# Transformer block on one core: reordering the chunk-inverse step of the gated DeltaNet pass

**Profiler page.** The page is one execution under the profiler, slowest core; times in us unless marked ns, Lnnn a source line. Parts: engine busy times, 40 slices in busy tenths (PEclk is TensorE's granted clock), DMA queues, the critical chain, the costliest instruction groups (busy, mean ns, idle before and its releaser), DMA issues.

```text
span 2501.4 us, 41863 instructions
## 1 busy us (share of the span) xinstructions
PE 2224.0 (89%) x13920; PEld 1552.4 (62%) x13921; DVE 1482.6 (59%) x3775; ACT 695.3 (28%) x1701; POOL 386.4 (15%) x383
## 2 busy tenths in 40 slices
PE   7978888887888748999999775999999999999997
PEld 6867777776777647666666343555555555555554
DVE  2677676776767787998999915333333333333332
ACT  2322313133241323221232120322222222222322
POOL 0001000000100000000000001333333333333332
PEclk9988898988989878999999877999999999999998
DMA  5001000010100322221111226694667773799543
GB/s 185 20 9 37 27 10 29 9 37 1 37 28 9 95 84 71 76 77 65 45 59 48 75 90 262 239 383 161 262 263 302 304 279 116 309 411 378 212 181 123
DMA packets 120280, 338.14 MB, mean 135 GB/s; under 512 B 41640, under 2 KB 56104, under 8 KB 103792
## 3 DMA queue, kind: packets, MB, share of 16 engines
q1 hardware_dynamic: 94896, 278.05, 29.3%
q0 software_dynamic: 25280, 58.79, 6.9%
HBM read 293.75 MB, written 66.06 MB: 144 GB/s over the span
## 4 chain that ended last, share of the span: by engine, by line
PE 69%; DVE 20%; issue 5%; DMA 3%; ACT 2%; SPq 1%; POOL 0%; DVEq 0%; POOLq 0%; ACTq 0%
PE bank L2037 22%; PE bank L2049 11%; PE bank L1367 7%; PE bank L1402 7%; PE bank L431 6%; DVE conv_out L1558 4%; DVE base_blocks L979 3%; DVE base_update L976 3%; DVE qkv L900 2%; PE bank L2024 2%; PE bank L486 2%; PE bank L2045 2%; DMA expert_w<-in_w_up 1%; PE bank L444 1%; PE bank L1432 1%
## 5 line engine op out<-in xcount | busy, mean ns | idle before, releaser
L2037 PE MATMUL bank<-expert_w,gathered_T 128*64 128x256 f32 x4992 | 573.4, 382 | 11.7 <-issue 5.6
L2037 PEld LDWEIGHTS bank<-expert_w,gathered_T 128*64 128x64 f32 x4992 | 353.9, 137 | 230.0 <-issue 61.1
L431 PE MATMUL bank<-hT,mixer_weights 128*128 128x256 f32 x1536 | 355.7, 392 | 0.0
L431 PEld LDWEIGHTS bank<-hT,mixer_weights 128*128 128x128 f32 x1536 | 299.0, 197 | 43.1
L2049 PE MATMUL bank<-expert_w,hidden_T 128*64 128x512 f32 x1248 | 298.2, 598 | 0.0
L2162 DVE COPY gate_rows<-bank 128x128 f32<-128x128 f32 x156 | 45.5, 292 | 312.3 <-ACT sigmoid_gate L2099 312.3
L1367 PE MATMUL bank<-hT,mixer_weights 128*128 128x256 f32 x896 | 197.4, 382 | 0.8 <-ACT hT L1455 0.7
L1558 DVE SCALAR_TENSOR_TENSOR conv_out<-glu,dw_taps,conv_out 128x256 f32<-128x256 f32 x480 | 192.6, 477 | 0.0
L1367 PEld LDWEIGHTS bank<-hT,mixer_weights 128*128 128x128 f32 x896 | 171.3, 191 | 25.2 <-ACT hT L1455 1.6
L1558 DVE SCALAR_TENSOR_TENSOR conv_out<-qkv,dw_taps,conv_out 128x256 f32<-128x256 f32 x420 | 168.9, 478 | 0.0
L2243 POOL DMA_INDIRECT out<-normed_sums,entries_store x78 | 79.6, 1021 | 548.9 <-DVE normed_sums L2157 539.4
(11 more groups left out here) (308 smaller groups left out, 3202.1 us busy)
## 6 DMA issues: line engine op xcount, KB each, us to landing
expert_w<-in_w_gate SPq DMA_DIRECT2D x64, 1024.0 KB
expert_w<-in_w_up SPq DMA_DIRECT2D x64, 1024.0 KB
expert_w<-in_w_down SPq DMA_DIRECT2D x64, 1024.0 KB, 14.7
x_group<-in_x SPq DMA_DIRECT2D x16, 1024.0 KB, 5.5
residual<-in_x SPq DMA_DIRECT2D x8, 1024.0 KB, 9.3
x_rows<-x_mixed SPq DMA_DIRECT2D x8, 1024.0 KB, 5.1
h_rows<-h_ffn SPq DMA_DIRECT2D x8, 1024.0 KB, 7.4
mixer_weights<-in_w_in SPq DMA_DIRECT2D x3, 2048.0 KB, 18.4
```

The source lines that it names most:

```text
L431: ins = eng.matmul(dst[:, (q // 2) * G_TOK:(q // 2 + 1) * G_TOK], w_sb[:, k, c * P:(c + 1) * P], hT[:, k, :], start=(k == 0), stop=(k == K ...
L2037: ins = eng.matmul(bGU[part][q * TOK:(q + 1) * TOK, 0:2 * COLS], xT[:, c, j * TOK:(j + 1) * TOK], wgu[half][:, :, k, at:at + COLS], start= ...
```

**Starting point.**

| | before |
|---|---|
| median of 3 runs | 2508.86 us (2507.51 to 2509.16) |
| the profiled execution, its own time | 2503.5 us |
| span of its profile | 2501.4 us |
| mean granted TensorE clock | 0.934 |
| TensorE matmul busy | 2224.0 us (89%) |
| VectorE busy | 1482.6 us (59%) |
| ScalarE busy | 695.3 us (28%) |
| GpSimd busy | 386.4 us (15%) |

**Computes.**

```python
def chunked_gated_delta_rule(q, k, v, g, beta):      # 4 heads x 128, chunks of rows
    ...
    a_mat = jnp.where(strict, bc[..., :, None] * jnp.einsum('bhncd,bhnsd->bhncs', kc, kc) * decay, 0.0)
    rhs = jnp.concatenate([bc[..., None] * vc, (bc * jnp.exp(gc))[..., None] * kc], axis=-1)
    sol = lax.linalg.triangular_solve(a_mat + jnp.eye(CHUNK), rhs, left_side=True, lower=True, unit_diagonal=True)
    ...
    def step(S, inp):                                # the state S goes from chunk to chunk
        v_new = u_i - jnp.einsum('bhcd,bhde->bhce', w_i, S)
        o_i = jnp.einsum('bhcd,bhde->bhce', q_i, S) + jnp.einsum('bhcs,bhse->bhce', qk_i, v_new)
        S = S * gl_i[..., None, None] + jnp.einsum('bhcd,bhce->bhde', k_i, v_new)
        return S, o_i

def gated_deltanet(qkv, z, b_logit, a_logit, ...):
    qkv = jax.nn.silu(causal_dwconv(qkv, conv_w))    # 4 taps, 1536 channels
    ...
```

**Change tried.**

- The identity is combined with the blocks ahead of the DMA: `prepare` subtracts it from the compact rows (one more small VectorE operation for each tile), and the block constant becomes negative, so that `spread` alone gives the inverse's blocks. The two subtractions after the DMA, one on VectorE and one on GpSimd, are gone.
- VectorE spreads M right after the state's decay. The three convolution units that stood ahead of it follow it; the others stand in other places too. The first and the second level are each followed by up to 12 operations of convolution.
- TensorE does the four row transposes ahead of the squares of tile 0, and both `prepare` calls come one after the other; ScalarE follows the same order.
- Two units of the projection move from inside `inverses` to ahead of it (15 to 17, and twice 2 to 1).
- `norm` (ScalarE) and `normed` (VectorE) of a later group come earlier, `from_state` is split, and the y store is issued behind the loads of the compact blocks.

```diff
@@ -222,16 +222,15 @@
     o_sq = Signal(sem("p1_o_squared"))
     o_ln = Signal(sem("p1_o_ln"))
     o_rs = Signal(sem("p1_o_rstd"))
-    vec_in, difs, facs, a_mat, qk_d, reduced = parts(sem("p1_vec_differences_factors_a_qk_base"), 2, 3, 4, 2, 1, 1)
+    vec_in, difs, facs, a_mat, qk_d, reduced = parts(sem("p1_vec_differences_factors_a_qk_base"), 2, 3, 4, 2, 1, 2)
     vb_in = Signal(sem("p1_v_scaled"))
-    inv = Signal(sem("p1_inverse"), 13)
+    inv = Signal(sem("p1_inverse"), 12)
     base_in = Signal(sem("p1_base_blocks_in"), 2 * H * 16)
     sol_steps = Signal(sem("p1_base_steps"), 2 * (BASE - 2) + 1)
     base_out = Signal(sem("p1_base_inverse_out"), 32)
     rows_in = Signal(sem("p1_base_inverse_in"), 16)
     rowsT_in = Signal(sem("p1_base_inverseT_in"), 16)
     masked = Signal(sem("p1_base_masked"))
-    whole = Signal(sem("p1_base_whole"))
     expanded = Signal(sem("p1_base_expanded"), 2)
     rhs = Signal(sem("p1_rhs"), 2)
     o_q = Signal(sem("p1_o_state"))
@@ -362,9 +361,6 @@
 
             it.full(eng, "h3")
             load_x(it.g + 2)
-            if it.y_before:
-                it.taken(eng, "y1")
-                store_y(it.g - 1)
             if it.chain:
                 for j in range(2):
                     reduced.after(eng, it.g * 2 + j)
@@ -372,6 +368,9 @@
                         at = (j * H + h) * N_BASE
                         eng.dma_start(sol[at:at + N_BASE, :, :].rearrange("b r c -> b (r c)"),
                                       rows_A[:, j, h * BASE:(h + 1) * BASE]).then_inc(base_in.sem, 16)
+                if it.y_before:
+                    it.taken(eng, "y1")
+                    store_y(it.g - 1)
                 for n, blocks in enumerate((sol, solT)):
                     sol_steps.after(eng, it.g, sol_steps.per - 1 + n)
                     eng.dma_start(env["base_bounce"][n].rearrange("q (b r) c -> (q b) (r c)", b=N_BASE),
@@ -576,7 +575,7 @@
             difs.after(eng, T1, 1)
             a_mat.after(eng, T1)
             qk_d.after(eng, T1)
-            inv.after(eng, g, 3)
+            inv.after(eng, g, 2)
             settle()
             for j in range(2):
                 mid_x(j)
@@ -590,19 +589,19 @@
                 mid_d(j)
             fill(2)
             for j in range(2):
-                inv.after(eng, g, 4 * j + 7)
+                inv.after(eng, g, 4 * j + 6)
                 settle()
                 last_x(j)
-            fill(2)
+            fill(1)
             for j in range(2):
                 x_copied.after(eng, g, 5 + j)
                 settle()
                 last_d(j)
-            fill(2)
+            fill(1)
 
         def solved(it, j):
             T = it.g * 2 + j
-            inv.after(eng, it.g, 12 + j)
+            inv.after(eng, it.g, 11 + j)
             rhs.after(eng, T)
             for h in range(H):
                 ins = eng.matmul(B3[:, h, :], M[j][:, h, :], R[:, h, :], start=True, stop=True)
@@ -631,16 +630,16 @@
                     next(quarter, None)
 
             if it.chain:
+                transposes(it)
                 silu_done.after(eng, it.g)
                 prepare(it, 0)
-                transposes(it)
+                prepare(it, 1)
                 if it.y_before:
                     y_transpose(it, it.g - 1, 1)
-                prepare(it, 1)
                 key_value_transposes(it, 0)
                 fill(2)
                 state_products(it, 0)
-                fill(15 if it.fill else 14)
+                fill(17 if it.fill else 16)
                 inverses(it, fill)
                 solved(it, 0)
                 fill(1)
@@ -812,11 +811,11 @@
 
         def body(it):
             if it.chain:
+                take_h(it)
                 prepare(it, 0)
-                take_h(it)
+                prepare(it, 1)
                 if it.y_before:
                     take_y(it, 1)
-                prepare(it, 1)
                 take_keys(it, 0)
                 take(it, "ba")
                 z_sigmoid(it)
@@ -826,12 +825,12 @@
                     take(it, f"c{b}")
                     if not it.fill and b < 2:
                         take_glu(it, b)
+                norm(it.g + 2)
                 for j in range(2):
                     take_mid_x(it, j)
                 take(it, "c4")
                 for j in range(2):
                     take_last_x(it, j)
-                norm(it.g + 2)
                 take_new(it, 0)
                 take(it, "c5")
                 if not it.fill:
@@ -961,6 +960,9 @@
             masked.after(eng, T)
             eng.tensor_reduce(rows_A[:, j, :].rearrange("p (h c) -> p h c", c=BASE),
                               A_base[:, :, :].rearrange("p h (b c) -> p h c b", c=BASE), AX.X, ALU.add).then_inc(reduced.sem, 1)
+            r = rows_A[:, j, :].rearrange("p (h c) -> p h c", c=BASE)
+            reduced.after(eng, T, 1)
+            eng.tensor_tensor(r, r, mid(id_base[:, :], H), ALU.subtract).then_inc(reduced.sem, 1)
 
         def base_inverse(it):
 
@@ -998,18 +1000,19 @@
 
         def from_state(it, j):
             T = it.g * 2 + j
-            egc, egl = evecs[j][:, 0:4], evecs[j][:, 4:8]
+            egc = evecs[j][:, 0:4]
             ks_full.after(eng, T)
             eng.tensor_tensor(o[:, :, :], B4, bcast(egc, P), ALU.mult).then_inc(o_q.sem, 1)
+
+        def state_decay(it, j):
+            T = it.g * 2 + j
+            ks_full.after(eng, T)
             state.after(eng, T - 1)
-            eng.tensor_tensor(S[:, :, :], S[:, :, :], bcast(egl, P), ALU.mult).then_inc(st_dec.sem, 1)
+            eng.tensor_tensor(S[:, :, :], S[:, :, :], bcast(evecs[j][:, 4:8], P), ALU.mult).then_inc(st_dec.sem, 1)
 
         def transposed_bases(it):
             rowsT_in.after(eng, it.g)
-            r = rows_NT[:, :, :].rearrange("p j (h c) -> p (j h) c", c=BASE)
-            eng.tensor_tensor(r, mid(id_base[:, :], 2 * H), r, ALU.subtract).then_inc(inv.sem, 1)
             vhat_full.after(eng, it.g * 2 - 1)
-            inv.after(eng, it.g, 1)
             for j in range(2):
                 spread(eng, M[j], rows_NT, j).then_inc(inv.sem, 1)
 
@@ -1019,7 +1022,7 @@
                 d_full.after(eng, it.g, j + 1)
                 if j == 0 and n == 0:
                     expanded.after(eng, it.g)
-                    inv.after(eng, it.g, 3)
+                    inv.after(eng, it.g, 2)
                 eng.tensor_scalar(M[j][up, :, dn], d_mid[j][up, :, :], -1.0, None, ALU.mult).then_inc(inv.sem, 1)
                 eng.tensor_scalar(T_[j][dn, :, up], d_mid[j][dn, :, :], -1.0, None, ALU.mult).then_inc(inv.sem, 1)
 
@@ -1094,6 +1097,14 @@
                                                    op0=ALU.mult, op1=ALU.add)
                 ins.then_inc(conv_early, 1)
                 conv_done[0] = n + 1
+
+        def meanwhile(it, *units):
+
+            for b, half in units:
+                if it.fill:
+                    convolve(it, b, half)
+                else:
+                    conv_ops(4)
 
         def body(it):
             if it.chain:
@@ -1110,46 +1121,35 @@
                     glu_part(it, 0)
                 right_side(it, 0)
                 from_state(it, 0)
-                convolve(it, 0, 0)
-                convolve(it, 0, 1)
-                convolve(it, 1, 0)
+                state_decay(it, 0)
                 if not it.fill:
-                    conv_ops(12)
+                    conv_ops(9)
                 transposed_bases(it)
-                convolve(it, 1, 1)
                 if not it.fill:
                     glu_part(it, 1)
+                meanwhile(it, (0, 0), (0, 1), (1, 0))
                 for j in range(2):
                     mid_level(it, j)
-                convolve(it, 2, 0)
-                convolve(it, 2, 1)
-                if not it.fill:
-                    conv_ops(6)
+                meanwhile(it, (1, 1), (2, 0), (2, 1))
                 for j in range(2):
                     last_level(it, j)
-                convolve(it, 3, 0)
-                convolve(it, 3, 1)
-                if not it.fill:
-                    conv_ops(6)
+                normed(it.g + 2, (0,))
+                meanwhile(it, (3, 0), (3, 1))
                 decayed(it, 0)
-                convolve(it, 4, 0)
-                if not it.fill:
-                    conv_ops(4)
+                meanwhile(it, (4, 0))
                 new_state(it, 0)
                 scaled_values(it, 1)
                 output_sum(it, 0)
                 right_side(it, 1)
                 output_sumsq(it, 0)
-                normed(it.g + 2, (0,))
+                meanwhile(it, (4, 1), (5, 0), (5, 1))
+                decayed(it, 1)
+                normed(it.g + 2, (1,))
                 output_rows(it, 0)
+                state_decay(it, 1)
                 from_state(it, 1)
-                decayed(it, 1)
-                convolve(it, 4, 1)
-                convolve(it, 5, 0)
-                convolve(it, 5, 1)
                 new_state(it, 1)
```

(9 more changed lines are left out.)

**Effect.** Faster: a run takes 3.3% less time than it did.

| | before | after |
|---|---|---|
| median of 4 runs each | 2508.19 us | 2423.51 us (2422.32 to 2426.54) |
| ratio to before | | 0.9669 (95% interval 0.9651 to 0.9688) |
| span of the profile | 2501.4 us | 2421.6 us |
| mean granted TensorE clock | 0.934 | 0.944 |
| TensorE matmul busy | 2224.0 us (89%) | 2228.9 us (92%) |

The changed kernel is 84.7 us faster, inside the range of the prediction (2415 to 2468). TensorE's matmuls are busy as long as before: what went is idle time.

The account below looks back on a forecast made before the run. No engine is full; a steady group is one 107.8 us chain through all engines. 6.8 + 4, about 11 us for seven groups, 75 us, plus 5 to 8 in the last, less new waits: 71 us, giving 2438 us (2415 to 2468).

Parts of the forecast that it names:

- M spread at once: DeltaNet pass, before the inverse's middle level: TensorE, waiting for M, can go on some 6.8 us sooner in a group.
- The projection units: Two units moved ahead of the inverse's levels: about 3.5 us saved after M, most given back by VectorE before the SiLU.
- Preparing both tiles at once: From tile 0's squares to tile 1's mask: 20.4 us becomes 16 to 17; net 4 us, as held-back squares cost the tail's saving.
- the prediction's way to end slower: Row transposes wait for ScalarE's last output copy, delaying both tiles' squares 13 us a group against 11 gained: 2525 us; slower 0.05.
- The last group: Only three of twelve Conformer taps leave the place ahead of M, but more fill idle time: 5 to 8 us saved.

**Why the prediction was right, and where its steps missed.**

Times for one group are means of the first six steps from one group's M to the next.

The measured outcome, 2508.19 to 2423.51 us, has two main causes in the DeltaNet pass, both shown by runs: M, the block-diagonal matrix that the inverse's middle level starts from, is spread by VectorE before three units of its convolution and not behind them (alone in the kernel before 43.8 us), and two units of projection (8 matmuls of 256 columns) stand in front of M's first matmul instead of behind it (alone 33.6 us; both together 74.0 us). Taken out of the changed kernel they cost 50.6 and 32.3 us. The forecast was 2438 us. Its direction held, and so did its first step, M spread early; two of its other steps failed and met in the sum.

- **M spread at once: right, its size a little off.** The prediction put M 6.8 us sooner in a group, at a place where TensorE waited. With the spread alone moved, the way from GpSimd's mask of the second tile (its last step before the blocks leave by DMA) to M's first matmul fell from 41.5 to 36.2 us, so 5.3. Of the missing 1.5 us, 0.5 is the two spreads, which took 1.82 us instead of 1.29, beside GpSimd's work, and 0.4 is the subtraction of the identity, which that kernel still does ahead of the spreads and the changed one does not; VectorE also waited 0.7 us for the blocks to land. (The three units began at 454.14 us, with two instructions of 0.61 us, and not at 454.66, as the prediction read it.) In the changed kernel it is TensorE itself that comes to M last (36.4 us).
- **The strict order of an engine is what made this work.** With the three units put back ahead of it in the changed kernel, VectorE's spread began at 450.36 us, behind units that had begun at 444.09, though GpSimd, whose blocks land last, had begun to spread them at 445.41. The Trainium skill, page "TensorE: Matmul & The Clock Gate", section "Architectural detail: the array is 16× 32×32, not 1× 128×128", calls the queues of ScalarE and VectorE strict FIFO (first in, first out); the trace agrees.
- **The projection units: the step that failed.** The prediction said they save about 3.5 us behind M and that VectorE would give most of that back before the SiLU. It did not. The way from M to the solve fell from 20.5 to 14.5 us, and with the units alone moved in the kernel before the time fell by 33.6 us, with VectorE's order untouched and the way from the solve to the next squares, in which the SiLU lies, unchanged (25.3 us). VectorE had idle time enough in that stretch: 6.0 us ahead of the middle level's copies and 3.6 us ahead of the last level's, in the kernel before.
- **The clock was not in the sum.** 16 records of projection behind M took 5.86 us after an idle time of 8.79 us, at a granted clock of 0.50, and 3.72 us in the changed kernel, at 1.00: 2.1 us of the 6.0. It also adds to what each part costs when it is taken out: with the units put back alone, the 5 us from M's first matmul were at 0.66 in a group where TensorE had stood idle 3.11 us, and at 1.00 in one where it had been 2.24 us, and the way to the solve took 19.7 and 18.0 us. The length of this idle time does not settle it by itself: with the spread alone moved in the kernel before, the same 5 us were at 0.66 behind 1.83 us of idle and at 1.00 behind 2.35. The Trainium skill, same page, section "Part 1: The HAM clock gate", says: "the default state is throttled, and activity releases the throttle." The granted clock here agrees at both ends: 0.50 behind 8.79 us of idle time, 1.00 where TensorE came from work.
- **Preparing both tiles at once: wrong in sign.** The prediction let TensorE do the row transposes first and then both tiles' squares, brought the way from the squares to the mask from 20.4 to 16 or 17 us by it, and gave it 4 us net in a group. Only one step of seven got there, with 15.9 us, where 16 records of squares took 2.03 us at a granted clock of 0.91; the others took 18.4 to 19.0, among them the group where these records took 3.41 us at 0.50; what set the clock there is not shown. In the two traces it looked worth nothing (the preparing 20.5 to 18.2 us, the stretch ahead of it 25.3 to 27.2). With only that order undone in the changed kernel the time fell to 2404.92 us, so it costs 18.6 us. The prediction saw that the row transposes wait for ScalarE's output copies and hold the squares back, but set that against the tail that other parts of the change shorten: with the order undone, solve to squares takes 22.3 us, 3.0 less than before; with it, 27.2. The 4.9 us between them are the price, where the prediction's way to end slower had this wait at 13 us; 2.6 come back in the preparing and 0.9 before M.
- **The last group: right in size.** 5 to 8 us were forecast, as fewer convolution taps stand ahead of M and behind the pass; no run took this alone, but the way to its M fell from 43.1 to 40.9 us and the way from there to the next pass from 54.3 to 49.6, so 6.9 us.

The total came out within 15 us of the forecast by luck, because errors met. For one group it had 6.8 us for M, 4 for the preparing with what lies ahead of it, and next to nothing behind M; the traces have 5.1, 0.4 and 6.0. What the other parts (the places of the convolutions, the earlier `norm` and `normed`, the identity ahead of the DMA) bring was not run alone. Between the kernel with the two main parts (2436.30 us) and the changed one with its tiles prepared apart (2404.92 us) they stand for some 30 us; 20.7 of these are in the seven ways from the solve to the squares (176.8 to 156.1 us). The traces show what shortened these: in the first of the two ScalarE's SiLU waits 3.0 to 3.1 us for VectorE's last convolution taps in every step, 21.5 us in all, and starts 19.9 us after the solve; in the second it starts 16.8 us after it and does not wait, as these taps stand ahead of the second tile's reading of the state. Where the other 10 us or so come from stays open.

**What to carry to other kernels.**

Where one engine waits for another engine's result, look at what stands ahead of that result in program order: work that nobody waits for belongs behind it, and work of the waiting engine that is needed anyway belongs in front of the wait. An idle time of TensorE can cost twice, once as it passes and once in the clock of what follows: here, filling the last 2 to 4 us before M with work from behind it saved 3.5 us in a group where the clock had stayed up, and over 5 us where it had fallen. An order that shortens one stage can lengthen the one before: undo it alone before calling it a gain, since here it cost 18.6 us inside a change that won 84.7.

**What the runs showed of the hardware.**

In two places VectorE's instructions took longer beside GpSimd's. In the kernel after, two TENSOR_SCALAR instructions of 128x256 took 2.64 us at 426.74 while GpSimd's two spreads ran (426.14, 3.08 us), and 0.60 us with GpSimd idle, at 442.66:

```profile
442.66 0.60 DVE L896 TENSOR_SCALAR qkv<-u_raw,conv_taps 128x256 f32<-128x256 f32 x2
```

Multiplying A by its row factors took 0.74 us for tile 0, when GpSimd's mask of the decay matrix had 0.2 us left to run (until 383.3), and 1.67 us for tile 1, beside that mask (389.70 to 390.98); VectorE's two and GpSimd's two:

```profile
383.10 0.74 DVE L957 TENSOR_TENSOR a_mat<-a_mat,row_factors 128x512 f32<-128x512 f32 x1
...
389.86 1.67 DVE L957 TENSOR_TENSOR a_mat<-a_mat,row_factors 128x512 f32<-128x512 f32 x1
```

The same view, GpSimd's part:

```profile
382.03 1.27 POOL L1184 TENSOR_TENSOR decay_upper<-decay_upper,consts 128x512 f32<-128x512 f32 x1 [48.46 <-ACT decay_upper L758]
...
389.70 1.28 POOL L1184 TENSOR_TENSOR decay_upper<-decay_upper,consts 128x512 f32<-128x512 f32 x1 [4.42 <-ACT decay_upper L758]
```

The Trainium skill, page "SBUF — State Buffer", section "SBUF: two separate sides", says that VectorE and GpSimd share a pair of ports as "an exclusive lock, not a bandwidth split". The rows agree as far as they go, though GpSimd's spans are rough: the first pair of VectorE's operations ends near 429.4, just behind GpSimd's spreads (429.22).
